# One block for the prompt's and the sample's attention, and another order of work in large steps

## The diff under test

The block of `sample` is removed and its work is put into the block of `attend`. Its buffers become parts of those that the prompt no longer uses: value pages lie in the halves of the score and exponential maps (`maps`) that steps of at most four key blocks leave free, the sample's bias table in the biases of heads 1 and 2, its PSUM tiles in the halves of the prompt's. The constants are loaded once the first three heads' biases are added, eight value pages once only the four smallest steps are left to mix, and eight more (four issued by SyncE, four by ScalarE) once all is mixed. The scores of sample heads 0 and 1 are computed in the last four prompt steps, two groups in each. Besides, in steps with five and more key blocks TensorE does the values of step n-1 ahead of the turning of step n, and ScalarE copies outputs out ahead of the exponentials of step n+2.

```diff
+        maps = sb("maps", [P, 8, SEQ])
+        S = [[maps[:, 2 * k + j, :] for j in range(2)] for k in range(2)]
+        Ex = [[maps[:, 4 + 2 * k + j, :] for j in range(2)] for k in range(2)]
...
+        bs = done_biases[:, 0:H * KC].rearrange("p (h n) -> p h n", h=H)
+        sEx = [done_biases[:, H * KC + k * KC:H * KC + (k + 1) * KC] for k in range(2)]
+        two = done_biases[:, 6 * KC:6 * KC + NS]
+        sel = done_biases[:, 6 * KC + NS:6 * KC + NS + 2]
+        new = [s.bias0[:, NS * k:NS * (k + 1)] for k in range(H)]
+        own = [s.qT[1], s.qT[0], s.qT[2], s.qT[3]]
...
+        spS = [psS[k][:, 512:1024] for k in range(2)]
+        spP = [psS[k][:, 0:512] for k in range(2)]
+        spO = [psT[0:NS, 0:P], psT[NS:2 * NS, 512:512 + P], psO[0][0:NS, 0:P], psO[1][NS:2 * NS, 0:P]]
...
+        def v_page(n):
+
+            return maps[:, n, 512:1024] if n < 8 else maps[:, n - 8, 0:512]
...
+        def values_first(n):
+
+            return steps[n][1] >= 4
...
+                sp.wait_ge(biased, 2 * 3 * QB)
+                sp.dma_start(bs, io["c_bias_s"]).then_inc(m["consts_in"], 16)
+                sp.dma_start(two, io["c_two"]).then_inc(m["consts_in"], 16)
+                sp.dma_start(sel, io["c_sel"]).then_inc(m["consts_in"], 16)
+                sp.wait_ge(mixed, SMALL)
+                load_pages(sp, io, s, "cache_v", v_page, m["v_early"], 0, 8)
+                sp.wait_ge(mixed, LAST)
+                load_pages(sp, io, s, "cache_v", v_page, m["v_late"], 8, V_SPLIT)
+                sp.wait_ge(summed, LAST)
+                sp.dma_start(s.wg, io["ssm_w_glu"][0].rearrange("(k p) n -> p k n", p=P)).then_inc(m["glu_in"], 16)
...
+                def s_scores(h, g):
+                    if h == 0 and g == 0:
+                        pe.wait_ge(biased, 2 * SMALL)
+                        pe.wait_ge(zeroed, 3)
+                    if h == H - 1 and g == 0:
+                        pe.wait_ge(pages_kept, pages_before(LAST))
+                    if h >= 2 and g == 0:
+                        pe.wait_ge(m["biased"], h - 1)
+                    for b in (2 * g, 2 * g + 1):
+                        pe.matmul(spS[h % 2][NS * (b % 2):NS * (b % 2) + NS, 0:PAST], qm[:, h, b, :],
+                                  kc[:, NPG * b:NPG * (b + 1), h * P:(h + 1) * P], start=(g == 0), stop=(g == 3))
+                    if g == 3:
+                        pe.matmul(spS[h % 2][:, PAST:KC], qf[:, h, :], s.kT[:, h, SEQ:N], start=True, stop=True) \
+                            .then_inc(m["scored"], 1)
...
+                for n in range(LAST):
+                    if n + 2 < LAST:
                         scores(pe, n + 2)
                     if n < 3:
                         keep_busy(pe, s, psO[1][:, 2 * P:4 * P], 2)
+                    if n >= 1 and values_first(n):
+                        values(pe, n - 1)
                     turn(pe, n)
-                    if n >= 1:
+                    if n >= 1 and not values_first(n):
                         values(pe, n - 1)
-                values(pe, len(steps) - 1)
+                    if n >= SMALL:
+                        for g in ((0, 1), (2, 3))[(n - SMALL) % 2]:
+                            s_scores((n - SMALL) // 2, g)
+                values(pe, LAST - 1)
+                for h in range(2, H + 1):
+                    s_pairs(h - 2)
+                    if h < H:
+                        for g in range(4):
+                            s_scores(h, g)
+                s_values(0)
+                s_pairs(3)
+                s_values(2)
...
-                for n in range(len(steps)):
+                for n in range(LAST):
                     mix(n)
-                    if n + 2 < len(steps):
+                    if n + 2 < LAST:
                         add_bias(n + 2)
+                    if n == LAST - 2:
+                        dve.wait_ge(m["consts_in"], 48)
+                        nc.vector.scalar_tensor_tensor(sg[:, :], sel[:, 1:2], s.nlam[:, 0:1], sel[:, 0:1],
+                                                       ALU.mult, ALU.add).then_inc(m["sg_ready"], 1)
+                        s_bias(0)
+                dve.wait_ge(m["sg_ready"], 1)
+                s_scale(0)
...
+                kept = 0
                 exps(0)
                 exps(1)
-                for n in range(len(steps)):
+                for n in range(LAST):
                     keep_turned(n)
-                    if n + 2 < len(steps):
+                    while kept < (n if values_first(n) else n - 1):
+                        keep_out(kept)
+                        kept += 1
+                    if n + 2 < LAST:
                         exps(n + 2)
-                    if n >= 2:
-                        keep_out(n - 2)
-                keep_out(len(steps) - 2)
-                keep_out(len(steps) - 1)
+                    if n == LAST - 1:
+                        s_exp(0)
+                for n in range(kept, LAST):
+                    keep_out(n)
+                act.wait_ge(mixed, LAST)
+                load_pages(act, io, s, "cache_v", v_page, m["v_late2"], V_SPLIT, V_SPLIT + 2)
+                s_exp(1)
+                load_pages(act, io, s, "cache_v", v_page, m["v_late2"], V_SPLIT + 2, NB_DEC * NPG)
+                s_exp(2)
+                s_exp(3)
...
-V_SPLIT = 9
+V_SPLIT = 12
...
-def sample(nc, io, s):
...
-        sample(nc, io, s)
```

More of the change, by code:

```diff
@@ L103, in attend @@
         bias = [s.bias0] + [biases[:, h, :] for h in range(H - 1)]
-        S = [[sb(f"S{k}{j}", [P, SEQ]) for j in range(2)] for k in range(2)]
-        Ex = [[sb(f"Ex{k}{j}", [P, SEQ]) for j in range(2)] for k in range(2)]
+        maps = sb("maps", [P, 8, SEQ])
+        S = [[maps[:, 2 * k + j, :] for j in range(2)] for k in range(2)]
+        Ex = [[maps[:, 4 + 2 * k + j, :] for j in range(2)] for k in range(2)]
         w = [s.raw[:, SHARE_AT + k * SEQ:SHARE_AT + (k + 1) * SEQ] for k in range(2)]
@@ L115, in attend, with own_page @@
         psO = [c.enter_context(nc.psum_tensor(f"psO{k}", [P, 512], F32)) for k in range(2)]
+        KC = PAST + NS
+        STEP = NPG * NS + T_DEC
+        LAST = len(steps)
+        SMALL = LAST - 4
+        kc, qf = s.kc, s.qf
+        qm = s.qm[:, 0:H * NB_DEC * NS].rearrange("p (h b c) -> p h b c", h=H, b=NB_DEC)
+        done_biases = biases[:, 0:2, :].rearrange("p h n -> p (h n)")
+        bs = done_biases[:, 0:H * KC].rearrange("p (h n) -> p h n", h=H)
[4 more added lines that the diff above has]
+        own = [s.qT[1], s.qT[0], s.qT[2], s.qT[3]]
+        sg = sb("sg", [P, 1])
+        st = sb("sst", [P, H, 4])
+        spS = [psS[k][:, 512:1024] for k in range(2)]
+        spP = [psS[k][:, 0:512] for k in range(2)]
+        spO = [psT[0:NS, 0:P], psT[NS:2 * NS, 512:512 + P], psO[0][0:NS, 0:P], psO[1][NS:2 * NS, 0:P]]
+        names = ("consts_in v_early v_late v_late2 zeroed sg_ready scored biased negated exped "
+                 "scaled recip pairs pairs_kept summed o_out squared glu_in l_squared").split()
+        m = {n: sem("s_" + n) for n in names}
+        ssq = s.raw[0:NS, SHARE_AT:SHARE_AT + P]
+        def own_page(k, b, j):
+            at = b * (NPG * NS) + j * NS
+            return own[k][:, at:at + NS]
+        def v_page(n):
+            return maps[:, n, 512:1024] if n < 8 else maps[:, n - 8, 0:512]
         bias_in = [sem(f"bias_in{h}") for h in range(H)]
@@ L135, in _ @@
                         sp.wait_ge(tab_in, 16)
-                        load_pages(sp, io, s, "cache_k", s.kc, k_in)
+                        load_pages(sp, io, s, "cache_k", lambda n: s.kc[:, n, :], k_in)
                     if h > 0:
@@ L149, in _ @@
                 sp.wait_ge(vs_in, 16)
+                sp.wait_ge(biased, 2 * 3 * QB)
[8 more added lines that the diff above has]
+                sp.dma_start(s.wg, io["ssm_w_glu"][0].rearrange("(k p) n -> p k n", p=P)).then_inc(m["glu_in"], 16)
+                sp.wait_ge(m["glu_in"], 16)
             def scores(pe, n):
@@ new lines, in s_pairs @@
+                def s_pairs(h):
+                    pe.wait_ge(m["scaled"], h + 1)
+                    if h == 0:
+                        pe.wait_ge(biased, 2 * LAST)
+                        pe.wait_ge(m["consts_in"], 48)
+                    if h >= 2:
+                        pe.wait_ge(m["pairs_kept"], h - 1)
+                    for j in range(3):
+                        n = P if j < 2 else NS
+                        last = pe.matmul(spP[h % 2][0:n, j * NS:(j + 1) * NS], sEx[h % 2][:, j * P:j * P + n], two,
+                                         start=True, stop=True)
+                    last.then_inc(m["pairs"], 1)
@@ new lines, in s_values @@
+                def s_values(h0):
+                    both = (h0, h0 + 1)
+                    pe.wait_ge(m["pairs_kept"], h0 + 2)
+                    if h0 == 0:
+                        pe.wait_ge(turned_kept, LAST)
+                        pe.wait_ge(vs_in, 16)
+                        pe.wait_ge(m["v_early"], 16 * 8)
```

(184 more changed lines are left out.)

## What the kernel has to compute

```python
def diff_attend(q1, q2, k1, k2, v, q_pos, k_pos, lam):
    scale = HEAD_DIM ** -0.5
    dist = (q_pos[:, None] - k_pos[None, :]).astype(jnp.float32)
    bias = jnp.where(dist >= 0, -alibi_slopes()[:, None, None] * dist, -jnp.inf)
    s1 = jnp.einsum('nqhd,nkhd->nhqk', q1, k1, preferred_element_type=jnp.float32) * scale + bias
    s2 = jnp.einsum('nqhd,nkhd->nhqk', q2, k2, preferred_element_type=jnp.float32) * scale + bias
    w = jax.nn.softmax(s1, axis=-1) - lam * jax.nn.softmax(s2, axis=-1)
    return jnp.einsum('nhqk,nkhv->nqhv', w.astype(v.dtype), v)
```

## Where the time went without the edit

| what | before |
|---|---|
| time, median of 3 runs | 1107.24 us (1105.93 to 1112.73) |
| the profiled execution's own time | 1107.74 us |
| its span in the profile | 1106.0 us |
| TensorE matmuls busy | 1050.0 us (95%) |
| VectorE busy | 680.4 us (62%) |
| ScalarE busy | 522.9 us (47%) |
| GpSimd busy | 283.0 us (26%) |

### Its profile

The page is one execution under the profiler, slowest core; times in us unless marked ns, Lnnn a source line. Parts: engine busy times, 40 slices in busy tenths (PEclk is TensorE's granted clock), DMA queues, the critical chain, the costliest instruction groups (busy, mean ns, idle before and its releaser), DMA issues. The chain is left out here.

```text
span 1106.0 us, 18469 instructions
## 1 busy us (share of the span) xinstructions
PE 1050.0 (95%) x5674; PEld 852.7 (77%) x5675; DVE 680.4 (62%) x1322; ACT 522.9 (47%) x887; POOL 283.0 (26%) x681
## 2 busy tenths in 40 slices
PE   7999999999899978999988899999999999999994
PEld 5877889889677766688867788888888888887862
DVE  4548476441488835476667646744667698676658
ACT  4333233333478826422223335644555678575534
POOL 0632645820135250000000113231232323132200
PEclk9999999999999989999997999999999999999997
DMA  7231241204660063833323778667969799988554
GB/s 244 67 95 39 63 122 53 77 6 123 238 219 1 1 216 115 312 114 116 114 86 99 267 266 264 221 183 249 298 217 339 255 343 385 388 273 311 134 181 161
DMA packets 54166, 200.64 MB, mean 181 GB/s; under 512 B 12402, under 2 KB 18290, under 8 KB 47954
## 3 DMA queue, kind: packets, MB, share of 16 engines
q1 hardware_dynamic: 42866, 136.67, 34.9%
q0 software_dynamic: 7200, 26.43, 10.1%
q10 hardware_dynamic: 4032, 36.70, 8.4%
HBM read 163.49 MB, written 36.29 MB: 181 GB/s over the span
## 5 line engine op out<-in xcount | busy, mean ns | idle before, releaser
L2307 DVE TENSOR_TENSOR wlo<-raw,whi 128x1024 fp32r<-128x1024 f32 x192 | 221.9, 1220 | 46.8 <-ACT whi L2187 44.6
L2187 ACT ACTIVATE whi<-raw 128x1024 fp32r<-128x1024 f32 x184 | 179.3, 1049 | 36.1 <-PE psGU L2090 13.9
L2088 PE MATMUL psGU<-whi,exs 128*128 128x512 f32 x400 | 158.3, 396 | 4.7 <-DVE exs L2312 3.5
L2090 PE MATMUL psGU<-whi,exs 128*128 128x512 f32 x400 | 156.2, 390 | 0.0
L2089 PE MATMUL psGU<-wlo,exs 128*128 128x512 f32 x400 | 155.7, 389 | 0.0
L2088 PEld LDWEIGHTS psGU<-whi,exs 128*128 128x128 f32 x400 | 75.3, 188 | 20.5 <-issue 5.7
L2090 PEld LDWEIGHTS psGU<-whi,exs 128*128 128x128 f32 x400 | 75.1, 188 | 16.0
L2089 PEld LDWEIGHTS psGU<-wlo,exs 128*128 128x128 f32 x400 | 75.2, 188 | 15.1
L2039 POOL DMA_INDIRECT acc<-eyb,idxs x24 | 40.1, 1671 | 166.4 <-ACT eyb L2205 166.4
L2088 PE MATMUL psY<-whi,ehs 128*128 128x512 f32 x200 | 80.2, 401 | 0.2 <-DVE ehs L2363 0.2
L2090 PE MATMUL psY<-whi,ehs 128*128 128x512 f32 x200 | 78.2, 391 | 0.0
(11 more groups left out here) (458 smaller groups left out, 2219.2 us busy)
## 6 DMA issues: line engine op xcount, KB each, us to landing
raw<-in_moe_w_gate SPq DMA_DIRECT2D x16, 2048.0 KB, 9.8
raw<-in_moe_w_up SPq DMA_DIRECT2D x16, 2048.0 KB, 11.5
raw<-in_moe_w_down ACTq DMA_DIRECT2D x16, 2048.0 KB, 10.1
early<-in_w_in SPq DMA_DIRECT2D x27, 256.0 KB, 3.3
stg<-in_x_prompt SPq DMA_DIRECT2D x8, 512.0 KB, 4.3
kc<-in_cache_k SPq DMA_DIRECT2D x16, 256.0 KB, 5.2
mr<-in_w_out SPq DMA_DIRECT2D x8, 512.0 KB, 3.3
raw<-in_x_prompt SPq DMA_DIRECT2D x8, 512.0 KB, 5.0
```

What stands on the lines that cost most here:

```text
L2088: pe.matmul(out, hi, w_hi, start=(k == 0), stop=False)
L2090: last = pe.matmul(out, lo, w_hi, start=False, stop=(k == steps - 1))
L2187: nc.scalar.activation(whi[:, at], s.raw[:, at], ACT.Copy).then_inc(hi_made[i], 1)
L2307: nc.vector.tensor_tensor(wlo[:, at], s.raw[:, at], whi[:, at].bitcast(F32), ALU.subtract) \
```

## Expected

It took TensorE as the bound almost throughout, but the order of events as the limit in the sample stage. Merge 7 us plus new order 2 us made 9 us, giving 1098.3 us, with 8 chances in 10 for 1094 to 1103.5 us.

## Timing with the edit

Run time went down by 0.52%.

| what | after |
|---|---|
| time, median of 16 runs | 1103.24 us (1100.54 to 1107.61) |
| the kernel before in the same comparison, median of 16 runs | 1109.34 us (1104.56 to 1114.09) |
| ratio to before | 0.9948, 95% interval 0.9934 to 0.9962 |
| span of the profiled execution | 1101.1 us (before 1106.0 us) |

A forecast was written before the change was run, and what follows sets the result against it.

The forecast's parts named there:

- The size of the merge, 7 us: Prompt and sample stages in one block: 7.6 us removed, perhaps 1 us of gaps filled, 1.5 us given back, leaving 7 us.
- The barrier, 1.1 us: Between prompt and sample blocks: TensorE's 1.13 us of waiting after the prompt's last step, claimed to go with one block.
- the gaps that the moved scores fill, 1 us: Four smallest prompt steps: two sample heads' scores, about 4.6 us, moved there fill perhaps 1 us of gaps.
- new waits on pages: Last eight value pages issued only after the prompt's last mixing, four by ScalarE between exponentials: 1.5 us given back.
- the 3.8 us pause: Sample stage: TensorE stands 3.83 us after two heads' scores, as VectorE awaits the bias table; loading it early removes this.
- The slow clock behind a pause: Sample stage after the pause: granted clock falls to 0.66, slowing matmuls; about 2.7 us lost, removed by the early table.
- so I count 2 us: Prompt steps: new order of values and turning acts on TensorE's 8.7 us wait for mixed weights, saving 2 us.
- The strongest way to the other side: Outputs ahead of exponentials starve VectorE 0.5 us in each of sixteen large steps; late pages and slow clock: 1112 us.
- late value pages: Sample stage: value pages arriving late cost TensorE 6 us and bring a slow clock again.

## Review

### Why the prediction was wrong

The main cause of the measured outcome: eight of the sample's sixteen value pages are issued about 11 us sooner, during the prompt's last steps, and the sample's bias table sooner still, so that TensorE meets neither wait and no slow clock behind one. Issuing those eight pages only after the prompt, in an otherwise unchanged kernel, brought the time back to 1109.67 us (1.0008 of before); loading table and pages early while keeping two separate blocks gave 1103.75 us (0.9955) without merging any computation. The time was forecast at 1098.3 us, 9 us less than the 1107.24 us it started from, in a range that began at 1094 and ended at 1103.5 us; the comparison gave 1103.24 us against 1109.34 us, 6 us less.

- **The size of the merge, 7 us: right, in part by luck.** With both orders of work put back and the merge alone kept, the stretch from VectorE's mixing of the prompt's third step to the next stage's first matmul took 121.7 us against 128.4 us, 6.7 us less, and the kernel 0.9931 of the time before (0.9911 to 0.9951). Two terms of the sum missed in opposite directions. The barrier, 1.1 us, and the gaps that the moved scores fill, 1 us, were counted as gain, and in the traces they were worth 0.7 us together (122.4 us with early loads in two blocks against 121.7 us merged). For new waits on pages 1.5 us were given back, and the changed kernel's matmuls wait 0.2 us for them.
- **What the 7 us consist of: partly wrong.** The forecast put the 3.8 us pause down to the bias table and said that loading it early removes pause and slow clock. With two blocks and only the table loaded early the kernel took 1.0005 of the time before. TensorE then waited 3.75 us for value pages, and the granted clock was 0.83 in the ten microseconds in which that wait ended. Two loads stood one behind the other, and the trace of before names only the one met first. The sum came out because the change moves both. In the run with the table alone the DMA engines were 0.97 busy from 400 to 410 us, while SyncE and ScalarE both issued pages. The Trainium skill, in "Trainium Kernel Development and Optimization", section "Key Constraints", says that transfers issued from several queues run on the same 16 DMA engines and that issuing from more queues saves only issue time. The trace agrees in so far as two issuing queues left those engines full and TensorE waiting; an earlier start of half the pages removed the wait.
- **The slow clock behind a pause: right.** Before, TensorE stood 3.83 us, and from the end of that pause at 402.4 to 408.0 us the granted clock was 0.51, almost wholly the lower of the levels 1.2 and 2.4 GHz. About 2.7 of those 5.6 us were lost by it, an estimate, as much as the forecast put it at. After the change the clock was 1.00 throughout, and the same fifteen score matmuls took 1.89 us and not 3.62 us. With the pages late it was 0.61 from 410 to 420 us, behind a wait of 2.6 us that ended at 408.7 us, with a wait of 1.1 us inside the window. The Trainium skill, in "TensorE: Matmul & The Clock Gate", section "What's actually happening", says that the default state is the throttled one and that activity releases it. The trace agrees here: 0.51 behind the 3.83 us without a matmul, and 1.00 from 408 us on, with matmuls running again.
- **The step that failed: "so I count 2 us" for the new order in large steps.** It is a loss of 1.3 to 1.6 us in the traces. The prompt's part, from the third step's mixing of weights to the 29th's, grew from 89.4 to 91.3 us. With TensorE alone put back to turning step n's weights ahead of the values of step n-1, it was 89.4 us again, and the kernel took 1102.74 us (0.9943). With ScalarE alone put back to exponentials ahead of its copies of outputs, it was 92.8 us. The forecast read 8.7 us of TensorE waiting for mixed weights and took a part of it as gain. That wait did fall (8.4 to 3.9 us from the third step to the 29th), but turning later also hands the turned weights to ScalarE later, and ScalarE does the exponentials of two steps ahead only behind its copy of them. VectorE came to wait 4.8 us for exponentials in this stretch, where it had not waited for them before. At a step of four key blocks, where the order goes back to turning first, VectorE waited 0.91 us for them and TensorE's weight load then 0.88 us for VectorE.
- **The strongest way to the other side** named outputs ahead of exponentials as the danger. It was the wrong half: with values first, that order saves 1.6 us in the trace (124.6 against 123.0 us), and with turning first it is neutral (121.7 against 121.5 us). Its other half, late value pages, did not come about in the changed kernel; in the kernel that issues those pages only after the prompt the matmuls waited 3.7 us for them, not 6, and the gain was gone.

How sure this is: that the pages are the main cause is shown by whole times, 0.9948 (0.9934 to 0.9962) against 1.0008 (0.9986 to 1.0029) with the pages late. That the table early is not enough is shown too; that it is needed besides the pages was not tried, as no kernel loads the pages early and the table late. What the barrier and the scores moved into small steps are worth is open: 0.7 us between single traces, and whole times of 0.9955 (0.9936 to 0.9973) and 0.9931 (0.9911 to 0.9951) that overlap.

The split between merge and order rests on single profiled executions of each kernel. Their prompt parts repeat: 89.4 us in three kernels with turning first, 91.3 us in both that have values and outputs first. Two others with turning first showed 89.6 and 90.3 us, and their excess lies wholly between the third and the fourth mixing, right behind a slow clock (0.50 from 295.4 to 302.0 us and from 291.0 to 297.7 us, third mixing at 303.2 and 297.7 us). Counted from the fourth mixing the merge alone gives 7.0 us and the new order takes 1.6 us back. The whole times of the four orders (0.9931 to 0.9964) have overlapping intervals and do not rank them; their medians lean the same way, 1102.08 and 1102.74 us with turning first, 1103.24 and 1103.69 us with values first.

The stretch also ends too early to see one thing. In four of the eight executions profiled, among them the merge alone and the two blocks with early loads, the granted clock was 0.83 in the first ten microseconds of the next stage, behind a stand of 2.0 to 2.2 us at the border, and the first eight matmuls took 4.1 to 4.4 us. In the changed kernel, as in the one before, it was 1.00 and they took 2.7 us. No load is awaited there. Whether the orders of work bring this about or the single execution does is open.

### What to carry to other kernels

When a stage begins with a wait for a load, ask which load would be met next if that one were free, and move the start of all of them; removing the first alone gave no gain here (1.0005, 0.9983 to 1.0026). A later stage's loads can start early without a merged block: what they need is buffer space that the stage before has ceased to use, as the halves of the maps in its small steps. Before changing the order of work on one engine to fill its wait, follow what it hands over later because of that, through every engine's fixed order, back to itself: a wait that leaves TensorE and shows up on VectorE is not saved.

### What the runs showed of the hardware

The stretch ahead of the change has the same code in all kernels, yet the first score matmul of the prompt started anywhere from 283.2 to 293.2 us in the profiled executions. The windows say most of why: between 100 and 200 us the granted clock was 1.00 in the execution that started it at 283.39 us, 0.98 at 285.76 us, and 0.93 at 293.20 us. At 0.93 instead of 1.00 about 7 us of those 100 are lost, an estimate; the rest of the 9.8 us goes with longer waits of TensorE in the same code, 6.8 against 5.9 us for the first load and 5.1 against 2.3 us for weights that VectorE prepares. Together that is more than the whole change is worth: the profiled execution of the merge alone has a span of 1108.6 us with a median of 1102.08 us. Stretches with fixed ends inside the trace, and medians of many runs, are what could be compared.
